# Taking the identity filler products of TensorE out of a two-layer trunk

### Which function is being tuned?

```python
for layer in range(DEPTH):                 # DEPTH = 2
    if layer < N_A_LAYERS:                 # layer 0
        h = h + conformer_conv(rmsnorm(h, a_norm[i]), ...)
    else:                                  # layer 1
        h = h + nsa_attention(rmsnorm(h, b_norm[i]), ..., shared)
    h = h + moe_ffn(rmsnorm(h, ffn_norm[layer]), router_w, ...)
    if layer == N_A_LAYERS - 1:
        shared = nsa_shared_kv(h, kv_norm, w_kv, cmp_pe, ...)
...
u = h @ w_in                               # conformer_conv
a, b = jnp.split(u, 2, axis=-1)
u = a * jax.nn.sigmoid(b)
u = lax.conv_general_dilated(u, dw, ...) + dw_bias      # 31 taps, per channel
u = jax.nn.silu(rmsnorm(u, conv_norm))
return u @ w_out
...
scores = jax.nn.sigmoid(hf @ router_w)     # moe_ffn: best group, top 2 in it
y = (jax.nn.silu(hf @ w1[e]) * (hf @ w3[e])) @ w2[e]    # 16 experts
out = out + gate[:, e:e + 1] * y
```

### What was edited?

Every call of `keep_clock` is taken out, with the function; all other instructions, their order and their waits stay.

```diff
-def keep_clock(pe, M, bank, times):
-
-
-    for _ in range(times):
-        pe.matmul(M.ps[:, bank, 0:P], M.ident[:], M.ident[:], start=True, stop=True)
-
-
-def norm_pe(pe, M, s, spare=0):
-
-    keep_clock(pe, M, 0, spare)
+def norm_pe(pe, M, s):
+
     pe.wait_ge(s.hn, TC)
...
             pe.wait_ge(s_pool, 2)
-            keep_clock(pe, M, 5, 8)
             pe.wait_ge(s_rows, 16 * 10)
...
-            keep_clock(pe, M, 5, 8)
             pe.wait_ge(s_hn, TC)
             for b in range(4):
                 turn_pe(pe, M, b, M.hn).then_inc(s_tp, 1)
-            keep_clock(pe, M, 5, 12)
...
             mm.then_inc(s_ssum, 1)
-            keep_clock(pe, M, 7, 26)
...
-            norm_pe(pe, M, n, 16)
+            norm_pe(pe, M, n)
...
             mm.then_inc(s_lg, 1)
-            keep_clock(pe, M, 7, 47)
 
             pe.wait_ge(s_gm, 1)
...
-            keep_clock(pe, M, 7, 33)
...
-            norm_pe(pe, M, n, 26)
+            norm_pe(pe, M, n)
...
-            keep_clock(pe, M, 5, 17)
             for i in range(2):
                 pe.wait_ge(S["blk_lo"], i + 1)
...
-            keep_clock(pe, M, 5, 6)
             pe.wait_ge(S["kcn"], 2)
...
-            keep_clock(pe, M, 5, 12)
```

### Where does the old version spend its time?

The page is one execution under the profiler, slowest core; times in us unless marked ns, Lnnn a source line. Parts: engine busy times, 40 slices in busy tenths (PEclk is TensorE's granted clock), DMA queues, the critical chain, the costliest instruction groups (busy, mean ns, idle before and its releaser), DMA issues. The chain is left out here.

```text
span 1057.7 us, 14102 instructions
## 1 busy us (share of the span) xinstructions
PE 993.9 (94%) x5238; PEld 831.8 (79%) x5238; DVE 773.4 (73%) x892; ACT 630.1 (60%) x718; POOL 15.9 (2%) x25
## 2 busy tenths in 40 slices
PE   5999889999999999997999889898999999999996
PEld 5998778888788788874888857678888788788883
DVE  3899727588888887891756777527488898887891
ACT  4567324576877777761545556524476877776770
POOL 1000001000000000000000000001000000000000
PEclk9999898999999999999998999998999999999999
DMA  9751013299899998992457200013299899999951
GB/s 292 250 174 40 1 41 139 79 369 379 301 382 330 333 396 320 351 385 90 160 178 239 81 1 1 1 40 120 65 365 376 308 378 330 349 381 319 374 211 42
DMA packets 106785, 237.17 MB, mean 224 GB/s; under 512 B 6310, under 2 KB 15560, under 8 KB 106730
## 3 DMA queue, kind: packets, MB, share of 16 engines
q1 hardware_dynamic: 106624, 236.28, 63.2%
q10 hardware_dynamic: 106, 0.16, 0.1%
HBM read 234.33 MB, written 1.05 MB: 223 GB/s over the span
## 5 line engine op out<-in xcount | busy, mean ns | idle before, releaser
L167 DVE TENSOR_TENSOR lo<-raw,hi 128x2048 fp32r<-128x2048 f32 x220 | 501.6, 2290 | 118.1 <-ACT hi L162 117.1
L162 ACT CAST hi<-raw 128x2048 fp32r<-128x2048 f32 x220 | 419.7, 1915 | 132.5 <-PE ps L127 132.5
L125 PE MATMUL ps<-hi,xg_hi 128*128 128x512 f32 (+1 forms) x528 | 206.1, 392 | 5.2 <-DVE lo L167 4.2
L127 PE MATMUL ps<-hi,xg_lo 128*128 128x512 f32 (+1 forms) x528 | 202.7, 385 | 0.0
L126 PE MATMUL ps<-lo,xg_hi 128*128 128x512 f32 (+1 forms) x528 | 202.4, 385 | 0.0
L125 PEld LDWEIGHTS ps<-hi,xg_hi 128*128 128x128 f32 (+1 forms) x528 | 98.2, 186 | 28.3 <-DVE lo L167 8.4
L127 PEld LDWEIGHTS ps<-hi,xg_lo 128*128 128x128 f32 (+1 forms) x528 | 98.3, 186 | 20.6
L126 PEld LDWEIGHTS ps<-lo,xg_hi 128*128 128x128 f32 (+1 forms) x528 | 98.4, 186 | 19.0
L125 PE MATMUL ps<-hi,gut_hi 128*128 128x512 f32 (+1 forms) x272 | 104.0, 385 | 0.0
L127 PE MATMUL ps<-hi,gut_lo 128*128 128x512 f32 (+1 forms) x272 | 102.6, 380 | 0.0
L126 PE MATMUL ps<-lo,gut_hi 128*128 128x512 f32 (+1 forms) x272 | 102.5, 379 | 0.0
(11 more groups left out here) (275 smaller groups left out, 1226.8 us busy)
## 6 DMA issues: line engine op xcount, KB each, us to landing
raw<-in_moe_w SPq DMA_DIRECT2D x192, 1024.0 KB, 6.9
raw<-in_a_w_in SPq DMA_DIRECT2D x8, 1024.0 KB, 12.1
raw<-in_w_kv SPq DMA_DIRECT2D x6, 1024.0 KB, 7.0
raw<-in_a_w_out SPq DMA_DIRECT2D x4, 1024.0 KB, 6.7
raw<-in_b_w_in SPq DMA_DIRECT2D x4, 1024.0 KB, 5.1
raw<-in_b_w_out SPq DMA_DIRECT2D x4, 1024.0 KB, 5.7
h<-in_x SPq DMA_DIRECT2D x2, 512.0 KB, 7.5
gain<-in_ffn_norm SPq DMA_DIRECT2D x2, 512.0 KB, 7.8
```

The costliest lines, as they stand in the source:

```text
L125: pe.matmul(out, x[0], w[0], start=start, stop=False)
L127: return pe.matmul(out, x[1], w[0], start=False, stop=stop)
L162: self.nc.scalar.copy(self.M.hi[:, (self.off + i) % PARTS], self.M.raw[:, slot]).then_inc(self.hi, 1)
L167: eng.tensor_tensor(self.M.lo[:, x], self.M.raw[:, (self.off + i) % RAWS], self.M.hi[:, x], ALU.subtract).then_inc(self.lo, 1)
```

### How long did it take before?

| | before |
|---|---|
| time, median of 3 (lowest to highest) | 1064.3 us (1056.02 to 1064.33) |
| profiled execution: time, span | 1059.4 us, 1057.7 us |
| PE busy | 993.9 us (94%) in 5238 matmuls |
| DVE busy | 773.4 us (73%) |
| ACT busy | 630.1 us (60%) |
| filler matmuls (L271) | 88.6 us busy, 614 matmuls, mean 315 ns |
| mean granted TensorE clock | 0.979 of full speed |
| moved from HBM | 234.33 MB, 223 GB/s over the span |

### What was expected?

Short ScalarE and VectorE chains at phase borders, then TensorE, were taken to set the end. A 16 us gain against 20.5 us of cost made it 4 us slower, put at 1067 us, range 1057 to 1077 us.

### What happened to the run time?

Run time went up by 1.2%.

Without the fillers the kernel takes 1073.4 us (median of 4, 1072.38 to 1074.38). A further run of the kernel before puts its median at 1062.55 us; the ratio is 1.012, 95% interval 1.0075 to 1.0165. The profiled span went from 1057.7 to 1072.4 us, 14.7 us more. The profiled execution of the kernel before took 1059.4 us, 3.1 us less than its median, so the traces lie further apart than the medians (10.9 us).

A forecast was written before the change was run, and what follows sets the result against it.

The forecast's parts named there:

- The alternative that I had named for a time near 1077 us: Whole kernel: thin work at the low clock may not bring it back for longer than one filler row shows; near 1077 us.
- The fillers buy the clock, and removing them makes the kernel slower: Whole kernel: without fillers 16 us are gained and 20.5 us lost to the low clock, 4 us slower in sum.
- The routing ends give 6.3 us each: End of both routings: fillers outlast VectorE's last result and delay the next phase; removal gains 6.3 us each, 12.6 us together.
- A restart at the low clock costs 2.3 us, also at the two starts of expert jobs: Six places where TensorE sets the pace: a cold restart loses half of 4.7 us, 2.3 us each, or 14 us.
- The entries of the routings cost 3.5 us together: Entry of each routing: the 1.97 us of transposes double, 3.5 us lost together, with the router's products.
- The attention's first products cost 3 us: Start of the attention: its first 3.76 us of products lose some 3 us without fillers.
- First gated products and output product: Convolution: cold restarts cost 2.3 us at each; the output product's start gains 1.7 us without fillers.
- Projections and compression products: Projections and compression: cold restarts cost 2.3 us at each; the entry to the projections gains 0.6 us without fillers.

### Why the prediction came out at 1067 and the kernel at 1073

The main cause of the slowdown is that TensorE's clock, at 2.4 GHz in the kernel before, stands at 1.2 GHz in the work that follows the gaps on the way into each routing and into the attention. With only the 50 fillers of these three places put back, the kernel took 1061.52 us against 1062.38 us of the kernel before (ratio 0.9998, 0.9977 to 1.002), where without any it took 1073.4 us. By the lags of the traces the three places cost 8.5 of 15.1 us; the others are 2.1 in the convolution, 2.5 at the projections and the preparation of the attention, and 2.0 at the starts of the expert jobs. The 50 fillers gave back 2.9 us more than the three places, and why is not shown. That the clock is the means, and not that TensorE has something to issue, was shown by cutting every filler of the kernel before from 128 to 4 columns: the clock fell among them, and the 16 transposes behind them took 3.67 us, as with no fillers, and not 1.97. That kernel took 1111.17 us, for the most part by the length of the thin fillers at the low clock.

The time lies inside the stated range, 6 us above the forecast, but the kernel became 1.2% slower, and I had given a slowdown of over 1% a chance of 0.24, against 0.66 for a change within 1%. The alternative that I had named for a time near 1077 us, thin work at the low clock that does not bring the clock back, is what happened behind the gathers.

Point by point:

- *The fillers buy the clock, and removing them makes the kernel slower.* Right in direction; forecast 4 us slower, measured 10.9 us slower in the medians, 15.1 us between the last residual adds of the two traces (the traced execution before was 3.1 us below its median).
- *The routing ends give 6.3 us each.* Right for the start of the gather, the first TensorE work of the expert jobs: it came 6.3 us earlier, relative to what went before, in both layers. I had also written that these fillers run on at the low clock until their end, which was misread: in the second routing the clock was back at about 740.1 us, and they ended at 744.98.
- *A restart at the low clock costs 2.3 us, also at the two starts of expert jobs.* This is the step that failed. There the gather took 6.9 us instead of 3.6 and the small matmuls 3.52 instead of 1.90, which put the first expert product 4.9 us back; another 2.4 us were lost behind it. A restart cost 7.3 us, so each routing end lost 1 us instead of gaining 4: 10 us of the 11 by which forecast and traces differ. I had read from one row of fillers that about 4.7 us of busy PE bring the clock back. With the gather done three times over in the kernel without fillers the clock stayed low through 20.5 us of busy PE. Taking only the 33 fillers at the end of each routing out of the kernel before left its time as it was (1060.23 against 1060.47 us, ratio 1.0004, 0.997 to 1.0038), where the mis-sized step would have had 8 us less.
- *The entries of the routings cost 3.5 us together.* Measured 1.9 and 2.0 us.
- *The attention's first products cost 3 us.* They did (3.76 became 7.06 us), but 1.3 us more went in the scores behind them, which also ran at the low clock: 4.6 us.
- *First gated products and output product.* Forecast, with what the missing fillers free there, 2.0 us; measured 2.1. *Projections and compression products*: forecast 3.6, measured 2.5; at the projections the transposes brought the clock back 1.3 us before the first product.

The Trainium skill, "TensorE: Matmul & The Clock Gate", Part 1, says that the throttled clock is the default state and that activity releases it. The fillers agree, with the clock back 4.7 us after they began. The gather disagrees with reading "activity" as a busy PE: its 20.5 us of unbroken matmuls released nothing, and there the measurement decides.

One thing stays open. With the 33 fillers put back at the routing ends of the kernel without fillers, the clock rose for the gather and fell again during the 2.4 us of small matmuls behind it, 5.8 us after the last filler; in the kernel before, at the same place, it did not fall, though 6.3 us passed between the last filler and the first expert product. Whether the fall belongs to the small matmuls or to the gather ahead of them, and what decides between the two outcomes, no run here shows. Open is also what makes the gather differ from the fillers: in the profile both are products of 128x128 weights with 128 columns that keep PE and the weight loads busy all the time.

### What carries over to other kernels?

In this kernel filler work on TensorE was worth its place where it ended before the chain that TensorE waits for and where work at TensorE's pace followed: 50 of 307 did all that could be measured here. Fillers that end after the chain delay the next phase by the part that runs past it (6.3 of their 10.1 us, twice in this kernel) and must be priced against the work at the low clock that they prevent. Price that work from the kind of instructions that come first in the next phase, not from one mean restart: transposes and 512-column products brought the clock back 3.1 to 5.2 us after they began, 20.5 us of gather products and the 3.5 us of 4-column ones behind them did not at all.

### What did the runs show of the hardware that was not expected?

- Gather matmuls (128x128 weights, 128 columns) that kept PE at 100% in the profile for 20.5 us left the clock at 1.2 GHz. Identity products of float32, with the same weights and columns and as many in 4 us, lifted it 4.7 and 5.2 us after they began, and 16 transposes at 3.8 us.
- The clock fell while PE was busy: among fillers of 4 columns at about 163 us, 2 us after they had begun (with 1.7 us of idle time ahead of them), and during 16 matmuls of 4 columns at 768.0 us, after 3.6 us of gather at the full clock.
- In the first 20 us the profile gives the clock as 1.00, but 16 filler matmuls take 3.78 us there, 236 ns each; at 21.14 us 24 of them take 2.84 us, 118 ns each. The factor of two is the one between the levels 0.50 and 1.00, so the first rows of the clock are not to be trusted.
